# Selective scan: decay matrices of both directions summed per tile, state update and y fused head by head on VectorE

## The diff under test

The two directions of a tile are added as matrices on VectorE before the product with B times C, so that VectorE multiplies and TensorE runs eight products once per tile instead of once per direction. The evacuation of bank 5 and the state update become one fused instruction per head (eight of 128 x 64), with the head's decay as a scalar per partition. GpSimd's addition of `y_tmp` to y and the two `y_tmp` buffers go. VectorE's copying of decay rows (`apart`) moves from the fifth slot of a group to the sixth.

```diff
@@ gpsimd
-                if first:
-                    pool.wait_ge(*upto(K.xd_done, g * LAT_TILES + s % SLOTS + 1))
-                else:
-                    pool.wait_ge(*upto(K.y_added, g * SLOTS + [o[1] for o in LAT_ORDER].index(t) + 1))
-                pool.wait_ge(*upto(K.y_read, s + 1))
-                pool.tensor_tensor(y_of(t, g), y_of(t, g), K.y_tmp[s % 2][:, :], ALU.add).then_inc(K.y_added.h, 1)
+                if s + 1 < N and (s + 1) % SLOTS < LAT_TILES:
+                    skip(s + 1)
@@ tensor
-            def within(k):
...
+            def within(p):
+                g, t = tile_at(p)
+                pe.wait_ge(*upto(K.m_done, p + 1))
+                if p:
                     pe.wait_ge(*upto(K.yd_read, p))
                 for h in range(GH):
-                    mm = pe.matmul(K.bank[4][:, h * HEAD_DIM:(h + 1) * HEAD_DIM], K.decay[:, k % 3, h, :],
-                                   cols(t, g)[:, h * HEAD_DIM:(h + 1) * HEAD_DIM], start=k % 2 == 0 and h == 0, stop=k % 2 == 1,
-                                   skip_group_check=True)
+                    mm = pe.matmul(K.bank[4][:, h * HEAD_DIM:(h + 1) * HEAD_DIM], decay(2 * p)[:, h, :],
+                                   cols(t, g)[:, h * HEAD_DIM:(h + 1) * HEAD_DIM], start=True, stop=True)
...
-                within(s)
+                if j % 2:
+                    within(s // 2)
@@ vector
-            def matrices(k):
-                g, d, t = diag(k)
-                dve.wait_ge(*upto(K.l_done, k + 1))
-                m = K.decay[:, k % 3, :, :]
+            def matrices(p):
+                g, t = tile_at(p)
+                m = decay(2 * p)
+                dve.wait_ge(*upto(K.l_done, 2 * p + 2))
+                dve.tensor_tensor(m, m, decay(2 * p + 1), ALU.add).then_inc(K.both_done.h, 1)
+                dve.wait_ge(*upto(K.both_done, p + 1))
                 dve.tensor_tensor(m, m, K.cbT[:, t, :].unsqueeze(1).to_broadcast([P, GH, P]), ALU.mult).then_inc(K.m_done.h, 1)
...
-                link(dve.tensor_tensor(view(state), view(state), bc8(K.cs_exp[:, c:c + GH]), ALU.mult))
                 dve.wait_ge(*upto(K.st_done, k + 1))
-                dve.tensor_tensor(state, state, K.bank[6][:, :], ALU.add).then_inc(K.state_done.h, 1)
+                for h in range(GH):
+                    of = slice(h * HEAD_DIM, (h + 1) * HEAD_DIM)
+                    ins = dve.scalar_tensor_tensor(state[:, of], state[:, of], K.cs_exp[:, c + h:c + h + 1], K.bank[6][:, of],
+                                                   ALU.mult, ALU.add)
+                ins.then_inc(K.state_done.h, 1)
...
-            matrices(0)
...
                 dve.wait_ge(*upto(K.yo_done, s + 1))
-                if s >= 2:
-                    dve.wait_ge(*upto(K.y_added, s - 1))
-                dve.tensor_tensor(view(K.y_tmp[s % 2][:, :]), view(K.bank[5][:, :]), bc8(K.cs_exp[:, CS + at(d, t, g):][:, 0:GH]), ALU.mult)\
-                   .then_inc(K.y_read.h, 1)
+                if j < LAT_TILES:
+                    dve.wait_ge(*upto(K.xd_done, g * LAT_TILES + j + 1))
+                else:
+                    dve.wait_ge(*upto(K.y_read, g * SLOTS + [o[1] for o in LAT_ORDER].index(t) + 1))
+                c = CS + at(d, t, g)
+                for h in range(GH):
+                    of = slice(h * HEAD_DIM, (h + 1) * HEAD_DIM)
+                    ins = dve.scalar_tensor_tensor(y_of(t, g)[:, of], K.bank[5][:, of], K.cs_exp[:, c + h:c + h + 1],
+                                                   y_of(t, g)[:, of], ALU.mult, ALU.add)
+                ins.then_inc(K.y_read.h, 1)
...
-                if s + 1 < N:
-                    matrices(s + 1)
+                if j % 2 == 0:
+                    matrices(s // 2)
...
-                if j == 4 and g + 1 < G:
+                if j == 5 and g + 1 < G:
                     apart(g + 1)
```

More of the change, by code:

```diff
@@ L2367, in scan_stage @@
     base = {s: s.n for s in (K.small_loaded, K.scan_staged, K.cs_done, K.cs_read, K.decay_done, K.dts_done, K.turned, K.b_read,
-                             K.cb_done, K.cb_read, K.bd_done, K.bc_done, K.l_done, K.m_done, K.yd_done, K.yd_read, K.yo_done,
-                             K.y_read, K.y_added, K.y_whole, K.xd_done, K.st_done, K.state_done, K.xdts_done, K.ln_done, K.y_done, K.ss_done,
+                             K.cb_done, K.cb_read, K.bd_done, K.bc_done, K.l_done, K.m_done, K.both_done, K.yd_done, K.yd_read, K.yo_done,
+                             K.y_read, K.y_whole, K.xd_done, K.st_done, K.state_done, K.xdts_done, K.ln_done, K.y_done, K.ss_done,
                              K.std_done, K.rstd_done)}
@@ L2385, in scan_stage, with decay @@
     y_of = lambda t, g: K.y[:, LAT_TILES if t == 0 and g % 2 else t, :]
+    def decay(k):
+        return K.decay[:, 2 if k % 2 else k // 2 % 2, :, :]
     def last_update(g, d, slot):
@@ L2414, in scaled_for_state, with skip @@
                                    ALU.mult).then_inc(K.xdts_done.h, 1)
+            def skip(s):
+                g, d, t = lat(s)
+                p = g * LAT_TILES + READY.index(t)
+                if g and t:
+                    pool.wait_ge(*upto(K.y_done, p - LAT_TILES + 1))
+                elif g > 1:
+                    pool.wait_ge(*upto(K.y_done, p - 2 * LAT_TILES + 1))
+                pool.tensor_tensor(view(y_of(t, g)), view(cols(t, g)), bc8(K.d_skip[:, g * GH:(g + 1) * GH]), ALU.mult)\
+                    .then_inc(K.xd_done.h, 1)
             def whole(p):
@@ L2418, in whole @@
                 pool.wait_ge(*upto(K.yd_read, p + 1))
-                pool.wait_ge(*upto(K.y_added, complete(p) + 1))
+                pool.wait_ge(*upto(K.y_read, complete(p) + 1))
                 pool.tensor_tensor(y_of(t, g), y_of(t, g), yd(p), ALU.add).then_inc(K.y_whole.h, 1)
@@ L2425, in _ @@
                 scaled_for_state(k)
+            skip(0)
             for k in in_slot(0):
@@ L2428, in _ @@
             for s in range(N):
-                g, d, t = lat(s)
-                first = s % SLOTS < LAT_TILES
-                if first:
[L2432 to L2438, removed]
                 for k in in_slot(s + 1):
                     scaled_for_state(k)
-                if first:
-                    pool.wait_ge(*upto(K.xd_done, g * LAT_TILES + s % SLOTS + 1))
-                else:
-                    pool.wait_ge(*upto(K.y_added, g * SLOTS + [o[1] for o in LAT_ORDER].index(t) + 1))
-                pool.wait_ge(*upto(K.y_read, s + 1))
-                pool.tensor_tensor(y_of(t, g), y_of(t, g), K.y_tmp[s % 2][:, :], ALU.add).then_inc(K.y_added.h, 1)
+                if s + 1 < N and (s + 1) % SLOTS < LAT_TILES:
+                    skip(s + 1)
                 if s in whole_in:
@@ L2486, in decay_rows @@
                 mm.then_inc(K.bc_done.h, 1)
-            def within(k):
-                p = k // 2
-                g, d, t = diag(k)
-                pe.wait_ge(*upto(K.m_done, k + 1))
-                if k % 2 == 0 and p:
+            def within(p):
+                g, t = tile_at(p)
+                pe.wait_ge(*upto(K.m_done, p + 1))
+                if p:
                     pe.wait_ge(*upto(K.yd_read, p))
                 for h in range(GH):
-                    mm = pe.matmul(K.bank[4][:, h * HEAD_DIM:(h + 1) * HEAD_DIM], K.decay[:, k % 3, h, :],
-                                   cols(t, g)[:, h * HEAD_DIM:(h + 1) * HEAD_DIM], start=k % 2 == 0 and h == 0, stop=k % 2 == 1,
-                                   skip_group_check=True)
+                    mm = pe.matmul(K.bank[4][:, h * HEAD_DIM:(h + 1) * HEAD_DIM], decay(2 * p)[:, h, :],
+                                   cols(t, g)[:, h * HEAD_DIM:(h + 1) * HEAD_DIM], start=True, stop=True)
                 mm.then_inc(K.yd_done.h, 1)
@@ L2566, in decays @@
                 act.wait_ge(*upto(K.bc_done, k + 1))
-                if k >= 3:
-                    act.wait_ge(*upto(K.yd_done, k - 2))
+                if k % 2 == 0 and k >= 4:
+                    act.wait_ge(*upto(K.yd_done, k // 2 - 1))
+                if k % 2 and k >= 3:
+                    act.wait_ge(*upto(K.both_done, k // 2))
                 for h in range(GH):
                     c = (d * LAT_TILES + t) * H32 + g * GH + h
-                    ins = act.activation(K.decay[:, k % 3, h, :], K.bank[2 * (k % 2) + h // 4][:, h % 4 * P:(h % 4 + 1) * P], ACT.Exp,
+                    ins = act.activation(decay(k)[:, h, :], K.bank[2 * (k % 2) + h // 4][:, h % 4 * P:(h % 4 + 1) * P], ACT.Exp,
                                          bias=K.cs_neg[:, c:c + 1])
@@ L2611, in _ @@
                     p = s // 2
-                    act.wait_ge(*upto(K.yd_done, s + 1))
+                    act.wait_ge(*upto(K.yd_done, p + 1))
                     if p >= 2:
@@ L2750, in scan_stage @@
                      (K.turned, 2 * G), (K.b_read, 2 * G), (K.cb_done, G), (K.cb_read, G), (K.bd_done, G), (K.bc_done, N), (K.l_done, N),
```

(6 more changed lines are left out.)

## What the kernel has to compute

```python
def ssd_scan(xs, dt, a_neg, bm, cm, init_state, with_outputs):
    ...
    decay_states = jnp.exp(a_cs[..., -1:] - a_cs)
    states = jnp.einsum('bcsgn,bcgrs,bcsgrp->bcgrpn', bc, decay_states, x_dt)
    ...
    new_states = jnp.einsum('bgrzc,bcgrpn->bzgrpn', decay_chunk, states)
    ...
    lmat = jnp.exp(segsum(a))
    cb = jnp.einsum('bclgn,bcsgn->bcgls', cc, bc)
    y_diag = jnp.einsum('bcgrls,bcsgrp->bclgrp', cb[:, :, :, None] * lmat, x_dt)
    y_off = jnp.einsum('bclgn,bcgrpn,bcgrl->bclgrp', cc, prev_states, jnp.exp(a_cs))
    return (y_diag + y_off).reshape(b, length, g, r, p), final_state
...
y = y_f + y_b + xs.astype(jnp.float32) * d_skip...
y = y.reshape(bsz, length, SSM_D_INNER) * jax.nn.silu(z.astype(jnp.float32))
```

## Baseline

| what | before |
|---|---|
| median of 3 runs | 3793.25 us |
| lowest to highest | 3792.61 to 3794.79 us |
| profiled execution: time | 3791.88 us |
| profiled execution: span | 3790.1 us |
| granted TensorE clock, mean | 0.986 |
| busy share PE / DVE / ACT / POOL | 96% / 58% / 36% / 22% |

### Its profile

How to read it: one execution, slowest core, us unless ns; L and a number is a source line. 1 busy time by engine, 2 the same in 40 slices (tenths; PEclk the granted TensorE clock), 3 DMA queues, 4 the chain that set the end, 5 groups by cost and what they waited for, 6 DMA issues and landing times. The chain is left out here.

```text
span 3790.1 us, 53852 instructions
## 1 busy us (share of the span) xinstructions
PE 3636.6 (96%) x20043; PEld 2976.4 (79%) x20043; DVE 2182.2 (58%) x3423; ACT 1367.7 (36%) x2405; POOL 832.5 (22%) x588
## 2 busy tenths in 40 slices
PE   7999999999999999999999999999989989899998
PEld 5876688888878777777787888888878876687886
DVE  5748656566573564444446566565566728855445
ACT  3347532221243574222337622221224334523222
POOL 1500013213132111222220013213110009811222
PEclk9999999999999999999999999999999999999999
DMA  5234223232322212444320023232321240132331
GB/s 187 67 120 136 67 89 117 105 116 98 107 79 67 79 46 89 156 155 155 114 69 2 13 83 127 106 115 93 112 67 51 70 149 15 42 100 89 100 100 66
DMA packets 191993, 352.37 MB, mean 93 GB/s; under 512 B 42236, under 2 KB 43853, under 8 KB 191821
## 3 DMA queue, kind: packets, MB, share of 16 engines
q1 hardware_dynamic: 187693, 340.83, 27.4%
q10 hardware_dynamic: 4144, 9.44, 0.7%
HBM read 341.71 MB, written 16.92 MB: 95 GB/s over the span
## 5 line engine op out<-in xcount | busy, mean ns | idle before, releaser
L569 POOL TENSOR_TENSOR x<-x,scaled_buf 128x512 f32<-128x512 f32 (+1 forms) x360 | 495.0, 1391 | 2141.9 <-DVE scaled_buf L561 2141.6
L129 DVE TENSOR_TENSOR w_lo<-raw,w_hi 128x2048 fp32r<-128x2048 f32 x198 | 466.1, 2354 | 683.7 <-ACT w_hi L123 675.0
L123 ACT ACTIVATE w_hi<-raw 128x2048 fp32r<-128x2048 f32 x197 | 377.0, 1914 | 1286.6 <-PE psum L386 1284.2
L384 PE MATMUL psum<-hT_hi,w_hi 128*128 128x512 f32 (+1 forms) x1888 | 668.4, 354 | 3.7 <-DVE hT_lo L848 2.0
L385 PE MATMUL psum<-hT_lo,w_hi 128*128 128x512 f32 (+1 forms) x1888 | 665.1, 352 | 0.0
L386 PE MATMUL psum<-hT_hi,w_lo 128*128 128x512 f32 (+1 forms) x1888 | 664.9, 352 | 0.0
L384 PE MATMUL psum<-w_hi,uT_hi 128*128 128x512 f32 x1280 | 503.0, 393 | 0.0
L386 PE MATMUL psum<-w_hi,uT_lo 128*128 128x512 f32 x1280 | 498.7, 390 | 0.0
L385 PE MATMUL psum<-w_lo,uT_hi 128*128 128x512 f32 x1280 | 498.2, 389 | 0.0
L561 DVE TENSOR_TENSOR scaled_buf<-psum,gate 128x512 f32<-128x512 f32 x360 | 244.9, 688 | 337.5 <-PE psum L386 291.9
L384 PE MATMUL psum<-w_hi,hT_hi 128*128 128x512 f32 x1072 | 420.4, 392 | 2.0 <-DVE hT_lo L848 1.0
(11 more groups left out here) (292 smaller groups left out, 4879.4 us busy)
## 6 DMA issues: line engine op xcount, KB each, us to landing
raw<-in_w_mlp SPq DMA_DIRECT2D x64, 1024.0 KB, 5.3
raw<-in_ff_w SPq DMA_DIRECT2D x64, 1024.0 KB, 5.4
mod_wide<-in_w_mod SPq DMA_DIRECT2D x32, 1536.0 KB, 8.6
mod_wide<-in_w_mod SPq DMA_DIRECT2D x8, 3072.0 KB, 10.6
raw<-in_ssm_w_in SPq DMA_DIRECT2D x20, 1024.0 KB, 5.2
mod_slab<-in_w_mod SPq DMA_DIRECT2D x8, 2048.0 KB, 8.0
raw<-in_a_w_qkv SPq DMA_DIRECT2D x12, 1024.0 KB, 5.2
raw<-in_b_w_qkv SPq DMA_DIRECT2D x12, 1024.0 KB, 5.2
```

Source lines behind the costliest of these rows:

```text
L123: act.activation(K.w_hi[h][:, :, :], K.raw[h][:, :, :], ACT.Copy).then_inc(K.hi_done.h, 1)
L129: dve.tensor_tensor(K.w_lo[h][:, :, :], K.raw[h][:, :, :], K.w_hi[h][:, :, :].bitcast(F32), ALU.subtract).then_inc(K.lo_done.h, 1)
L384: pe.matmul(out, hi_a, hi_w, start=first, stop=False, **check)
L569: pool.tensor_tensor(x, x, K.scaled_buf[:, j % 2, :], ALU.add).then_inc(K.added.h, 1)
```

## Timing with the edit

The kernel needs nearly the same time, 0.27% more.

| what | before | after |
|---|---|---|
| median, 10 runs each on one chip | 3793.71 us | 3804.6 us |
| lowest to highest | 3791.62 to 3796.37 us | 3801.88 to 3807.64 us |
| ratio after to before | | 1.0027, 95% interval 1.0019 to 1.0035 |
| span of the profiled execution | 3790.1 us | 3800.1 us |
| granted TensorE clock, mean over the span | 0.986 | 0.981 |

The change made the kernel 0.27% slower, some 10 us. All of it lies in the scan: from VectorE's first copy of the scan to its first instruction of the stage behind it, the profiled execution before took 201.6 us and the one after 211.9.

The account below looks back on a forecast made before the run. VectorE alone was to set the scan's pace afterwards. Terms: y +29, updates -4, idle time -15, contention -10, and 2 less at the ends, about -2 us; forecast 3791 us, between 3769 and 3816.

Parts of the forecast that it names:

- step 2: VectorE's matrix work in the scan: additions replace 16 of 32 products one for one; less GpSimd contention gives back 10 us.
- Step 1: VectorE's 16.7 us wait before its product from bank 5: halving TensorE's narrow products removes most, counted as 15 us.
- Step 3: Ends of the scan: 2 us less, because an addition on GpSimd leaves the last chain.

## Afterwards

### Why the prediction was wrong

**The main cause.** VectorE sets the pace of the scan, and the change gave it more to do than it had idle time to give. Over the 32 slots of the scan, counted on VectorE from the start of its first evacuation of y (its reading of the product with the state out of bank 5) to the start of its last, its work rose by 18.3 us, from 145.9 to 164.1 without idle time. Only 8.8 us of idle time were taken up, 16.3 before and 7.4 after; the difference, 9.4 us, is what the kernel lost there, with 0.8 us more at the two ends of the scan. The largest new term is the evacuation of y, 29.8 us. With one instruction of 512 columns in place of the eight (the scale left out) the kernel ran at 0.9973 of the kernel before instead of 1.0027. With the additions of matrices left out it ran at 0.9974. Both times only VectorE's work was cut.

**What was right.** The prediction priced y at 29 us more and the updates at 4 less; they came to 29.8 more and 4.6 less. Its price of a fused instruction, 0.20 us, was 0.19. That is partly luck: it took 0.24 us for one of 128 columns, half of what two take, and expected half the columns to cost less. But each of those two lasted 0.28 of their 0.48 us together, so they started 0.20 us apart, and halving the columns saved next to nothing. The prediction also said that VectorE alone would set the pace afterwards. As against TensorE that holds: when TensorE was filled with unread products, more than it had been spared, the kernel took 3804.38 us, 1.0021 of before, so the time that TensorE saved was worth nothing. GpSimd still mattered, as step 2 shows.

**Step 1 that failed: the halved products on TensorE take most of the 16.7 us for which VectorE waits before y (15 counted).** Of VectorE's idle time 8.8 us went. Before, it waited for TensorE at y in 18 of the 32 slots, mostly about 1 us each, and most of these waits did vanish; but over the whole scan the waits before the update rose from 4.1 to 7.4 us. And the halving was not what took the idle time. With the products halved and y as it was before the change, VectorE stood still for 16.5 us of the slots, as long as before. With all narrow products back on TensorE and only y and the update fused (and so without GpSimd's additions to y), it was 6.0 us, and with TensorE filled by unread products the same. What stays, mostly at the ends of groups, is a chain between the two engines that has little to do with the narrow products: TensorE's product for an update goes to bank 6 and waits until the update before it has read that bank, and the next update waits for that product. Part of the 7.4 us after is TensorE's clock. Here are TensorE's products at the end of the first group after the change, and the granted clock; L2505 is the product for an update, L2495 are the narrow products and L2534 is the product with the state:

```profile
start us, us, engine line op out<-in xcount [idle before <-releaser]
...
3171.47 1.10 PE L2505 MATMUL psum<-xdts,B_tok 128*128 128x512 f32 x2 [1.82 <-DVE state L2659]
...
3175.39 1.10 PE L2505 MATMUL psum<-xdts,B_tok 128*128 128x512 f32 x2 [1.89 <-DVE state L2666]
3176.32 3.07 PE L2495 MATMUL psum<-x_tok,decay 128*128 128x64 f32 x16
3179.18 2.02 PE L2534 MATMUL psum<-state,BC 128*128 128x512 f32 x2
```

```profile
core 0: us, PE busy (x) PEld busy (x) DVE busy (x) ACT busy (x) POOL busy (x), PEclk, DMA share, GB/s
...
3170.00:3175.00 5.00, 2.02 (x6) 1.05 (x6) 5.00 (x19) 1.47 (x6) 3.08 (x2) 1.00 0.17 43
3175.00:3180.00 5.00, 4.61 (x19) 3.79 (x20) 3.06 (x12) 1.28 (x5) 1.04 (x1) 0.68 0.00 0
3180.00:3185.00 5.00, 5.00 (x11) 2.53 (x10) 3.61 (x17) 1.37 (x6) 4.90 (x5) 0.64 0.19 52
```

TensorE was busy 2.02 of 5 us, waiting twice for VectorE's state; then the granted clock was 0.68 and 0.64, a mixture of the levels 1.2 and 2.4 GHz. The 16 narrow products took 3.07 us and the product with the state 2.02, and VectorE waited 2.40 us for it. At the end of that group before the change, at a clock of 1.00, such products took 1.89 and 1.08:

```profile
3174.66 1.89 PE L2495 MATMUL psum<-x_tok,decay 128*128 128x64 f32 x16
3176.40 1.08 PE L2535 MATMUL psum<-state,BC 128*128 128x512 f32 x2
```

With the unread products the clock was 0.99 over the scan, and 2.0 us of the slots came back. This is a real loss, but the smaller part.

**Step 2 that failed: the additions replace the products one for one, and 10 us of contention come back.** The product with z and the copying of decay rows did give back 11.7 us (8.5 + 3.2). But the matrices cost 5.2 us more, 50.0 against 44.8, though GpSimd was busy about half as long (85 of 160 us in place of 154). With y and update fused and nothing summed they cost 41.0 us, and that kernel ran at 1.0000 of the kernel before. By estimate 3 of the 5.2 us are not contention: 32 and not 31 of these instructions lie in the slots, and a product starts 1.26 us after the addition that it waits for, where the next instruction starts 1.14 us after a product. The rest is that contention on the matrices did not fall. The two wide instructions (L2644 the addition, L2646 the product) now stand back to back in every second slot, behind the fused instructions that release GpSimd's work. VectorE and GpSimd around one such pair after the change:

```profile
start us, us, engine line op out<-in xcount [idle before <-releaser]
...
3202.82 1.27 POOL L2434 TENSOR_TENSOR y<-y,x_tok 128x512 f32<-128x512 f32 x1 [13.49 <-DVE y L2730]
3204.06 4.17 POOL L2417 TENSOR_TENSOR xdts<-x_tok,dts 128x512 f32<-128x512 f32 x2
3204.13 1.22 DVE L2644 TENSOR_TENSOR decay<-decay 128x1024 f32<-128x1024 f32 x1
...
3205.38 1.95 DVE L2646 TENSOR_TENSOR decay<-decay,cbT 128x1024 f32<-128x1024 f32 x1
```

and two slots earlier, from 3195.5 to 3198 us, where GpSimd had nothing to do:

```profile
3195.57 1.22 DVE L2644 TENSOR_TENSOR decay<-decay 128x1024 f32<-128x1024 f32 x1
3196.82 1.23 DVE L2646 TENSOR_TENSOR decay<-decay,cbT 128x1024 f32<-128x1024 f32 x1
```

GpSimd had waited 13.49 us for y; once it came, its addition was followed at once by two scalings that stood behind it in program order. The product beside them took 1.95 us instead of 1.23. The addition before it was not slowed, but the two scalings took 4.17 us, where one alone takes 1.04. Over the slots, 15 of the 32 wide instructions took 1.90 to 2.17 us, each beside GpSimd, and 17 took 1.21 to 1.23, 11 of them with GpSimd idle. Before, all 31 products ran beside GpSimd, but most took only 1.34 to 1.59 us. Why a meeting costs VectorE more after the change is not shown. With GpSimd's instructions cut to 64 columns (seven of eight heads left out), the means of additions and products fell from 1478 and 1691 ns to 1231 and 1270, 10.8 us in the slots, and the kernel ran at 0.9985 of before. The fused instructions, which read PSUM, took 1.60 to 1.63 us per eight beside a busy and an idle GpSimd. The Trainium skill, SBUF — State Buffer, section "Who interferes with whom", says that a VectorE instruction with two SBUF inputs contends with a GpSimd instruction that reads SBUF, and one with at most one such input, outside the two-port modes, does not; the trace agrees, with 1.95 against 1.23 us for the one and no change for the other. So half as much work on GpSimd did not halve what it cost the matrices: it met fewer of the wide instructions, and those lost more.

**Step 3 that failed: 2 us less at the ends, a term that the prediction took from no row.** Ahead of the slots the scan took 1.05 us more: the fused update waits for TensorE's product with all of its 1.6 us, where before the scaling of the state ran during that wait. Behind the slots 0.2 us went, not 2. An addition did leave GpSimd there, but the last chain now runs from VectorE's last product (its end at 3307.25 us) through TensorE's eight products and ScalarE to GpSimd:

```profile
3307.30 3.68 PE L2495 MATMUL psum<-x_tok,decay 128*128 128x64 f32 x16 [2.14 <-DVE decay L2646]
...
3311.69 1.87 POOL L2434 TENSOR_TENSOR y<-y,x_tok 128x512 f32<-128x512 f32 x1 [5.53 <-ACT x_tok L2617]
```

Those products took 3.68 us at a granted clock of 0.50, against 2.00 at 1.00 before.

Together the three steps were off by 6.2 + 3.5 + 2.8 = 12.5 us (-8.8 for -15, -6.5 for -10, +0.8 for -2), which is the way from the forecast of 2 us less to the 10 us more; y, updates and small items together were off by 0.2.

**Neither part is slow by itself.** With the summed matrices and the fused update, but y as before, the kernel ran at 1.0001 of before: VectorE's work is 145.7 us again. With y and the update fused and nothing summed it ran at 1.0000: the work is 158.5 us and 10.3 us of idle time are taken up. Each alone still fits into the idle time and relief that VectorE had; both together do not. Summing alone, without the fused update, was not run.

### What to carry to other kernels

When one engine is already busy nine tenths of a stretch, work taken from the others is worth only the idle time that waits on them, so price a change by what it adds to that engine, and count which waits a chain keeps whatever the others do. Cutting one instruction of 512 columns into eight of 64 cost VectorE 1.53 us in place of 0.61 here, so it has to replace more than one wide instruction. For y it replaced one on VectorE, and cost more than the addition that GpSimd was spared gave back: 1.0027 of before, against 1.0001 with y as it was. For the update it replaced two and paid a little, but only because GpSimd slowed the first of them: the two took 1.69 us on the mean before, and 1.32 where they were not slowed. And how busy the other engine is does not foretell what contention costs: here its busy time nearly halved, and the matrices cost no less.

### What was not expected of the hardware

- Eight fused instructions of 64 columns with a scalar per partition, 0.19 us each from start to start, cost the same whether the PSUM operand is scaled or added (1.62 and 1.61 us for eight). The Trainium skill, VectorE: DVE Perf Modes, section "The TRN2 errata — SBUF-src ops pay a fixed extra latency per instruction", says that with operands in SBUF many small tiles pay a latency per tile that a large one pays once; the trace fits it, 1.53 us against 0.61 between the starts for the same 512 columns, though the wide instruction is another one (a scaling out of PSUM).
- The two wide instructions take 1.22 us beside an idle GpSimd, whether their second operand is another matrix or one broadcast over eight heads, and from 1.22 up to 2.17 us beside a busy one.
- The granted clock of TensorE fell within the scan once its products were halved: 0.91 on the mean from 3140 to 3300 us against 1.00 before, and 0.99 in the scan of the run that was filled with unread products. At the end of the first group it fell after waits of which the longest were 1.03, 1.82 and 1.89 us.
